# Side products one place up, with one more in the sampled part of a hybrid attention layer

## Chip, cores and metric

The kernel runs on one core of one Trainium2 chip. The metric is the device time of one execution, in microseconds (us); the median of several runs stands for a kernel. A profile is taken of one more execution.

## The reference, cut to what matters

Two layers of a decoder trunk, for 512 prompt tokens and 8 sampled sequences of 4 tokens with 2048 tokens of cached past, all float32. Per layer:

```
P = rmsnorm(x) @ w_in                       # q, k/v of three branches, gates, GLA q,k,v,r, merge gates
A = gates . (compressed attention, top-16 selected blocks, sliding window of 512)
B = gated linear attention(P) with per-head norm and swish gate
x += (sigmoid(gA) * (A @ w_pa) + sigmoid(gB) * (B @ w_pb)) @ w_out
x += (gelu(causal_dwconv3(h2 @ w_u)) * (h2 @ w_g)) @ w_down
```

The compressed branch turns the cached keys and values into 127 block keys and values per sequence, scores them, and the scores choose the blocks of the selected branch. The prompt and the samples share all weights.

## The kernel before

The program writes the instruction stream of each engine by hand, and the order on an engine is the order in the text. TensorE's stream of one layer is: query and key/value products; `turn` and `hidden` over 36 pieces of gathered cache rows (the compression); scores `sc` of the compressed keys, the last block `compressed(8)`, new-key scores `sn`, `knp`; the sampled part with two halves `hf` of four sequences each (window scores, window probabilities, window values; then the selected keys `turn_k` and `score_k`, probabilities `pt`, values `os`); the prompt's compressed part with four query tiles `qt` (`pc`, `pct`); 32 prompt units `j` (8 for each query tile: `score(j + 3)`, `turn(j)`, `values(j - 1)`); then linear attention, mixing, output and the feed-forward part.

A side product is a piece of the input projection that nothing needs yet. `SIDE_AT` (L199 to L211) says at which place which of them is issued: `("s", half, n)` in the sampled part, `("c", qt, n)` in the prompt's compressed part, `("u", j)` behind unit `j`. `qb0`, `qb1`, `kb0`, `kb1`, `rb00` to `rb11` and `ga0` to `ga7` are 16 matmuls of 128x128 weights on 272 columns (32 rows of the profile, as float32 takes two passes each). `vb0l`, `vb0h`, `vb1l`, `vb1h` are two token tiles of the value columns (L844), `vb0b` and `vb1b` the sampled tokens' (L854). VectorE's stream has a `side_copy` of the same place, which moves the result out of PSUM.

PSUM has eight banks. `POOLS` (L61) gives pairs of banks in turn: `T` has pairs 0-1 and 2-3, `S` pairs 4-5 and 6-7. `claim` makes TensorE wait until the user two claims back in the same pool is drained; `filled` and `drained` are the semaphores of a ticket. Side products take `T`, those behind units `S`, like the unit's scores.

The weights come through a ring of three slots. SyncE loads the next step of `WSTEPS` into a slot when the last product that read it is filled (`last_ticket`): `rb1` follows `vb0h`, `ma0` (with `ga0` and `ga1`) follows `vb1b`. GpSimd gathers the cached rows into four slots `XB`; the last block of the second half (`slc7`) takes the slot of its window rows and so waits for `ow1`, the window values of that half.

In the prompt units ScalarE keeps exponentials some units ahead:

```
ahead = j + 3 if j == 0 or ("u", j - 1) in SIDE_AT else j + 2
```

The forget gate's decay is computed in steps that are tied to units: on VectorE `DECAY_AT = {5: "x0", 9: "x1", 10: "abs", 13: "log", 14: "scan0", 15: "scan1", 16: "diff", 19: "q", 20: "k", 21: "kb", 22: "kd"}`, on ScalarE `DECAY_EXP_AT = {11: "ln", 17: "exp"}`.

Of the kernel before, what the change touches and what calls it, by code (L numbers as in the profile page):

```python
# [38 lines left out]
KC = D_MODEL // P  # L39
# [159 lines left out]
def side_steps():  # L199


    at = {("s", 0, 3): ("qb0",), ("s", 0, 2): ("qb1",), ("s", 0, 0): ("kb0",), ("s", 1, 1): ("kb1", "vb0b"), ("s", 1, 2): ("vb0l",),
          ("s", 1, 0): ("vb0h",), ("c", 0, 0): ("vb1l",), ("c", 0, 1): ("vb1h",), ("c", 1, 0): ("vb1b", "rb00"), ("c", 2, 0): ("rb01",),
          ("c", 3, 0): ("rb10",), ("c", 3, 1): ("rb11",)}
    units = QT * HEADS
    for j in range(units):
        for m in range(j * KC // units, (j + 1) * KC // units):
            at["u", j] = (f"ga{m}",)
    return at

SIDE_AT = side_steps()  # L211
# [23 lines left out]
def build(nc, S, ins, outs):  # L235
# [3 lines left out]
    with ctx:  # L239
# [551 lines left out]
        def _(pe):  # L791
# [90 lines left out]
            for l in range(DEPTH):  # L882
# [4 lines left out]
                s = wload("kv1")  # L887
# [6 lines left out]
                s = wload("kv2")  # L894
# [8 lines left out]
                s = wload("kv0")  # L903
# [6 lines left out]
                s = wload("gl")  # L910
# [75 lines left out]
                def side(place, pool="T"):  # L986

                    for name in SIDE_AT.get(place, ()):
# [8 lines left out]
                        else:  # L997
                            fm("T", name, s, P * int(name[-1]))

                pe.wait_ge(*S.at(pe, "qbd", 1))  # L1000
                pe.wait_ge(*S.drained(pe, "h7"))
                pe.wait_ge(*S.claim(pe, "T", "sc"))
                b = S.banks(pe, "sc")
                for i in range(NB):
                    bb = 32 * (i % 4)
# [22 lines left out]
                def window_scores(hf):  # L1028

                    s = xload(f"win{hf}")  # L1030
                    xw = XB[s].rearrange("p l c -> p (l c)").rearrange("p (b r c) -> p b r c", b=4, r=4)
                    for a in range(2):
                        pe.wait_ge(*S.claim(pe, "T", f"kw{hf}{a}"))
                        b = S.banks(pe, f"kw{hf}{a}")
                        for i in range(8):
                            mm = pe.transpose(PS[:, b + i // 4, P * (i % 4):P * (i % 4) + P], xw[:, 2 * a + i // 4, i % 4, 0:P], ident[:, :])
                        mm.then_inc(*S.fill(pe, f"kw{hf}{a}"))
                    pe.wait_ge(*S.claim(pe, "S", f"sw{hf}"))
                    b = S.banks(pe, f"sw{hf}")
                    for a in range(2):  # L1040
                        pe.wait_ge(*S.drained(pe, f"kw{hf}{a}"))
                    for b4 in range(4):
                        mm = pe.matmul(PS[32 * b4:32 * b4 + 32, b, :], qbd[:, 4 * hf + b4, :], KT[0][b4 // 2][:, b4 % 2, :],
                                       start=True, stop=True)
                    mm.then_inc(*S.fill(pe, f"sw{hf}"))


                def window_probabilities(hf):

                    pe.wait_ge(*S.at(pe, "es", 2 * hf + 1))  # L1050
                    pe.wait_ge(*S.claim(pe, "T", f"pw{hf}"))
                    b = S.banks(pe, f"pw{hf}")
                    for i in range(4):
                        pe.transpose(PS[:, b, P * i:P * i + P], zw[:, P * i:P * i + P], ident[:, :])
                    pe.transpose(PS[0:NS, b + 1, 0:P], zw[:, 512:512 + NS], ident[:, :]).then_inc(*S.fill(pe, f"pw{hf}"))
# [40 lines left out]
                for hf in range(2):  # L1096
                    if hf:
                        side(("s", hf, 1))
                        window_scores(hf)
                        window_probabilities(hf)  # L1100
                        window_values(hf)
                    side(("s", hf, 2))
# [44 lines left out]
                    for i in range(STRIDE):  # L1147
                        if i % 8 == 0:
                            pe.wait_ge(*S.drained(pe, f"pt{hf}{i // 8}"))
                        for b4 in range(4):  # L1150
                            bb = 32 * b4
                            s = xslot(f"slc{4 * hf + b4}")[0]
# [35 lines left out]
                units = [(qt, r, br) for qt in range(QT) for r in range(R) for br in range(2)]  # L1188
# [180 lines left out]
                for mm_ in range(4):  # L1369
                    s = wload(f"wo{mm_}")  # L1370
# [5 lines left out]
                for i in range(FFN // WCOLS):  # L1376
                    s = wload(f"u{i}")
# [75 lines left out]
        def _(act):  # L1453
# [4 lines left out]
            def run(out, in_, func, **kw):  # L1458
                return nc.scalar.activation(out, in_, func, **kw)  # L1459
# [25 lines left out]
            for l in range(DEPTH):  # L1485
# [193 lines left out]
                for t in range(5):  # L1679
                    nt = P if t < 4 else NS  # L1680
                    act.wait_ge(*S.filled(act, f"kd{t}"))
                    b = S.banks(act, f"kd{t}")
                    run(kdm[0:nt, t, :], PS[0:nt, b, 0:256], ACT.Copy).then_inc(*S.drain(act, f"kd{t}"))
                act.wait_ge(*S.drained(act, f"ga{KC - 2}"))
                act.wait_ge(*S.drained(act, f"ga{KC - 1}"))
                run(gaT[:, :, :], gaT[:, :, :], ACT.Sigmoid).then_inc(*S.inc(act, "merge_gate"))
# [80 lines left out]
        def _(dv):  # L1767
# [64 lines left out]
            for l in range(DEPTH):  # L1832
# [140 lines left out]
                def side_copy(place):  # L1973

                    for name in SIDE_AT.get(place, ()):
# [13 lines left out]
                            move = copy(two(dst[:, c, :]), pair2(b))  # L1989
                        move.then_inc(*S.drain(dv, name))  # L1990

                dv.wait_ge(*S.at(dv, "sc_root", 1))
                nc.vector.reciprocal(nr, nr).then_inc(*S.inc(dv, "dve_step"))
                dv.wait_ge(*S.last(dv, "dve_step"))
# [118 lines left out]
                for hf in range(2):  # L2113
                    if hf:
                        side_copy(("s", hf, 1))
                        window_scores(hf)
                    window_values(hf)
                    tt(selml[:, :, :], bc(selm[:, hf, 0:NSEL - 1].unsqueeze(1), [P, STRIDE, NSEL - 1]), bc(l_row[:, :].unsqueeze(2), [P, STRIDE, NSEL - 1]), ALU.add).then_inc(*S.inc(dv, "dve_step"))
                    dv.wait_ge(*S.last(dv, "dve_step"))
# [343 lines left out]
```

## Time and profile before

| | |
|---|---|
| median of three runs | 2481.9 us (2475.68 to 2482.9) |
| profiled execution | 2479.64 us, span 2477.9 us |
| mean granted clock of TensorE | 0.98 |
| TensorE busy | 2400.8 us, 97% of the span |
| VectorE, ScalarE busy | 808.3 us (33%), 540.0 us (22%) |
| HBM traffic | 98 GB/s over the span |

Times in the profile are microseconds from the start of the span. A row of a timeline has start, length, engine, line, operation, what is written and read, the count, and in brackets the idle time before it with what ended it. Matmuls overlap, so a row's length can reach a little into the next one. L1459, L1771, L1777 and L1780 are helpers of ScalarE and VectorE. A granted clock of 1.00 is 2.4 GHz, 0.50 is 1.2 GHz.

### The profile page before, as it was taken

To read this page: it belongs to the slowest core of one execution; us is meant where nothing else is said; L and a number is where in the kernel's file an instruction comes from. 1 tells how busy PE (TensorE), PEld (TensorE's weight loads), DVE (VectorE), ACT (ScalarE), POOL (GpSimd) and SP (SyncE) were. 2 spreads that over 40 slices of the span, in tenths; PEclk is the share of its full clock that TensorE was granted. 3 is DMA by queue.
4 is the path that set the end of the run, shared out by engine and by line. 5 is a ranking of instruction groups with operands and counts; after the bars stand their busy time and mean duration, and the time that the engine had idled before them with its cause. 6 is when DMAs were issued, how large, how long until landed. Compare 5 with 4: busy or idle time off the path is not lost.

```text
span 2477.9 us, 30964 instructions
## 1 busy us (share of the span) xinstructions
PE 2400.8 (97%) x13063; PEld 1930.4 (78%) x13063; DVE 808.3 (33%) x1893; ACT 540.0 (22%) x1091; POOL 105.3 (4%) x190
## 2 busy tenths in 40 slices
PE   8999899999999999999999998999999999999999
PEld 7787676668888888888887876866788888888887
DVE  4554335644124212110034543356441131212000
ACT  2253113541011111110013531145210111111000
POOL 4010000001000000000000100000010000000000
PEclk9998999999999999999999989999999999999999
DMA  6554511012222222212373534211122222222222
GB/s 215 183 194 171 218 52 52 19 34 90 85 71 68 68 68 69 82 50 70 76 261 128 208 142 187 69 35 35 37 88 80 76 68 68 69 68 76 62 70 71
DMA packets 186988, 237.55 MB, mean 96 GB/s; under 512 B 38047, under 2 KB 172704, under 8 KB 181984
## 3 DMA queue, kind: packets, MB, share of 16 engines
q1 hardware_dynamic: 175208, 133.11, 18.1%
q0 software_dynamic: 11200, 102.36, 10.9%
q8 instruction: 104, 1.70, 0.3%
q14 instruction: 32, 0.26, 0.0%
q10 hardware_dynamic: 444, 0.12, 0.0%
HBM read 222.76 MB, written 21.11 MB: 98 GB/s over the span
## 4 chain that ended last, share of the span: by engine, by line
PE 89%; DVE 5%; DMA 2%; ACT 2%; issue 1%; DVEq 0%; POOL 0%; SPq 0%; ACTq 0%; POOLq 0%
PE PS L822 50%; PE PS L1428 13%; PE PS L844 5%; PE PS L961 4%; PE PS L870 2%; DVE arena L1780 2%; PE PS L949 2%; DMA arena<-in_cache_kv_slc_dram,idx 2%; PE PS L1195 1%; ACT arena L1459 1%; PE PS L1206 1%; PE PS L441 1%; PE PS L1111 1%; DVE arena L1771 1%; PE PS L1153 1%
## 5 line engine op out<-in xcount | busy, mean ns | idle before, releaser
L822 PE MATMUL PS<-hT,ring 128*128 128x272 f32 x4352 | 1013.8, 395 | 3.2 <-DVE small L2201 3.1
L822 PEld LDWEIGHTS PS<-hT,ring 128*128 128x128 f32 x4352 | 828.2, 191 | 183.2 <-issue 12.9
L1459 ACT ACTIVATE arena<-PS 64x512 f32<-64x512 f32 (+13 forms) x481 | 240.4, 522 | 1243.3 <-PE PS L822 560.1
L1428 PE MATMUL PS<-arena,ring 128*128 128x272 f32 x1408 | 323.9, 393 | 1.9 <-DVEq L2416 1.9
L1428 PEld LDWEIGHTS PS<-arena,ring 128*128 128x128 f32 x1408 | 267.0, 190 | 57.4 <-DVEq L2416 2.7
L1780 DVE COPY arena<-PS 64x512 f32<-64x512 f32 (+4 forms) x201 | 142.7, 710 | 258.3 <-PE PS L949 100.3
L1771 DVE TENSOR_TENSOR arena<-PS,arena 128x544 f32<-128x544 f32 (+3 forms) x124 | 76.0, 624 | 400.7 <-PE PS L822 382.6
L822 PE MATMUL PS<-arena,ring 128*128 128x272 f32 x768 | 177.2, 393 | 3.1 <-DVE arena L1771 3.1
L822 PEld LDWEIGHTS PS<-arena,ring 128*128 128x128 f32 x768 | 145.8, 190 | 33.9 <-DVE arena L1771 4.0
L1777 DVE SCALAR_TENSOR_TENSOR arena<-arena,prm 128x32 f32<-128x32 f32 (+1 forms) x176 | 88.0, 500 | 248.8 <-ACT arena L1459 245.5
L1771 DVE TENSOR_TENSOR xT<-PS,xT 128x544 f32<-128x544 f32 x32 | 23.2, 725 | 388.6 <-PE PS L1428 305.7
L844 PE MATMUL PS<-ring,hT 128*128 128x256 f32 x640 | 144.5, 386 | 0.6 <-ACT qT L1459 0.6
L961 PE MATMUL PS<-arena 128*128 128x256 f32 (+1 forms) x576 | 135.9, 381 | 5.8 <-ACT arena L1459 3.7
L844 PEld LDWEIGHTS PS<-ring,hT 128*128 128x128 f32 x640 | 122.4, 193 | 22.8 <-issue 4.6
L961 PEld LDWEIGHTS PS<-arena 128*128 128x128 f32 x576 | 102.5, 196 | 23.4 <-issue 6.8
L1459 ACT ACTIVATE arena<-arena 128x544 f32<-128x544 f32 (+6 forms) x110 | 71.4, 673 | 114.4 <-DVE arena L1777 71.1
L1459 ACT ACTIVATE arena<-xT,prm 128x544 f32<-128x544 f32 x32 | 23.5, 745 | 267.2 <-DVE xT L1771 264.7
L1459 ACT ACTIVATE arena<-arena,small 128x128 f32<-128x128 f32 (+3 forms) x128 | 70.6, 556 | 35.3 <-DVE small L1777 34.8
L949 PE MATMUL PS<-ident,arena 128*128 128x128 f32 (+1 forms) x576 | 72.2, 268 | 0.6 <-DVE kv_kT L1780 0.6
L822 PE MATMUL PS<-qT,ring 128*128 128x272 f32 x256 | 71.4, 440 | 0.0
L949 PEld LDWEIGHTS PS<-ident,arena 128*128 128x128 f32 (+1 forms) x576 | 63.2, 140 | 7.5 <-issue 1.5
L822 PEld LDWEIGHTS PS<-qT,ring 128*128 128x128 f32 x256 | 53.9, 215 | 14.5 <-issue 2.1
(304 smaller groups left out, 1671.8 us busy)
## 6 DMA issues: line engine op xcount, KB each, us to landing
ring<-in_w_up_dram SPq DMA_DIRECT2D x88, 512.0 KB, 4.5
ring<-in_w_in_dram SPq DMA_DIRECT2D x68, 512.0 KB, 4.8
ring<-in_w_down_dram SPq DMA_DIRECT2D x32, 384.0 KB, 3.7
ring<-in_w_down_dram SPq DMA_DIRECT2D x32, 320.0 KB, 4.4
arena<-in_state_kv_win_dram POOLq DMA_DIRECT2D x4, 2048.0 KB, 15.7
ring<-in_w_out_dram SPq DMA_DIRECT2D x16, 512.0 KB, 4.1
out_dram<-in_state_kv_win_dram POOLq DMA_DIRECT2D x2, 4064.0 KB, 23.6
ring<-in_w_in_dram SPq DMA_DIRECT2D x16, 256.0 KB, 5.0
```

The source lines that it names most:

```text
L441: mm = pe.matmul(PS[HD * g:HD * g + HD, VBANKS[qt % 2], P * r:P * r + P], kv[:, t, 1 + br, P + HD * g:P + HD * g + HD], PTp[j % 2][:, g, P ...
L822: mm = pe.matmul(PS[0:m, b + a, 0:HALF], weight(k), rhs(k)[:, HALF * a:HALF * a + HALF], start=(k == 0), stop=(k == nk - 1))
L844: mm = pe.matmul(out, hT[:, k, P * t:P * t + nt], w[:, k, c0:c0 + n], start=(k == 0), stop=(k == KC - 1))
L870: mm = pe.matmul(PS[:, b + a, 0:HALF], w[:, k, P * i:P * i + P], raw[:, k, HALF * a:HALF * a + HALF], start=(k == 0), stop=(k == KC - 1))
L949: mm = pe.transpose(PS[:, b + r // 4, P * (r % 4):P * (r % 4) + n], XB[s][0:n, 8 * q + r, P * c:P * c + P], ident[0:n, 0:n])
L961: mm = pe.matmul(out, w1[:, c, 4 * q + pr, :, :], XT[j % 2][:, pr, :, 0:n], start=(q == 0 and pr == 0), stop=(q == 1 and pr == 3))
L1111: mm = pe.transpose(PS[:, b + i, P * m:P * m + P], XB[s][:, 4 * j + m, 0:P], ident[:, :])
L1428: mm = pe.matmul(PS[:, b + a, 0:HALF], w[:, k, :], aT[:, 11 * half + k, HALF * a:HALF * a + HALF], start=(half == 0 and k == 0), stop=(hal ...
L1459: return nc.scalar.activation(out, in_, func, **kw)
L1771: return nc.vector.tensor_tensor(out, a, b_, op)
L1777: return nc.vector.scalar_tensor_tensor(out=out, in0=a, scalar=s_, in1=b_, op0=op0, op1=op1)
L1780: return nc.vector.tensor_copy(out, a)
```

## The change

One more side product stands in the sampled part, and the others move one place up. `vb0l` is issued ahead of the compressed scores at the new place `("s", 0, 4)`; `vb0h` at the new place `("s", 1, 3)` between window scores and window probabilities of the second half; `vb1l`, `vb1h`, `vb1b` with `rb00`, `rb01`, `rb10`, `rb11` follow each one place earlier; place `("c", 0, 1)` is empty; `ga0` takes the last place of the prompt's compressed part, and the units have `ga1` to `ga7` behind units 4, 9, 13, 18, 22, 27 and 31 (before: `ga0` to `ga7` behind 3, 7, 11, 15, 19, 23, 27, 31). `sc` claims a pair of pool `S` where it claimed one of `T`. ScalarE also waits for `ga0` ahead of the sigmoid of the merge gates.

```
-    at = {("s", 0, 3): ("qb0",), ("s", 0, 2): ("qb1",), ("s", 0, 0): ("kb0",), ("s", 1, 1): ("kb1", "vb0b"), ("s", 1, 2): ("vb0l",),
-          ("s", 1, 0): ("vb0h",), ("c", 0, 0): ("vb1l",), ("c", 0, 1): ("vb1h",), ("c", 1, 0): ("vb1b", "rb00"), ("c", 2, 0): ("rb01",),
-          ("c", 3, 0): ("rb10",), ("c", 3, 1): ("rb11",)}
+    at = {("s", 0, 4): ("vb0l",), ("s", 0, 3): ("qb0",), ("s", 0, 2): ("qb1",), ("s", 0, 0): ("kb0",), ("s", 1, 1): ("kb1", "vb0b"),
+          ("s", 1, 3): ("vb0h",), ("s", 1, 2): ("vb1l",), ("s", 1, 0): ("vb1h",), ("c", 0, 0): ("vb1b", "rb00"), ("c", 1, 0): ("rb01",),
+          ("c", 2, 0): ("rb10",), ("c", 3, 0): ("rb11",), ("c", 3, 1): ("ga0",)}
     units = QT * HEADS
     for j in range(units):
-        for m in range(j * KC // units, (j + 1) * KC // units):
-            at["u", j] = (f"ga{m}",)
+        for m in range(j * (KC - 1) // units, (j + 1) * (KC - 1) // units):
+            at["u", j] = (f"ga{m + 1}",)
...
+                side(("s", 0, 4))
                 pe.wait_ge(*S.at(pe, "qbd", 1))
                 pe.wait_ge(*S.drained(pe, "h7"))
-                pe.wait_ge(*S.claim(pe, "T", "sc"))
+                pe.wait_ge(*S.claim(pe, "S", "sc"))
...
                         window_scores(hf)
+                        side(("s", hf, 3))
                         window_probabilities(hf)
...
+                act.wait_ge(*S.drained(act, "ga0"))
                 act.wait_ge(*S.drained(act, f"ga{KC - 2}"))
...
+                side_copy(("s", 0, 4))
                 dv.wait_ge(*S.at(dv, "sc_root", 1))
...
                         window_scores(hf)
+                        side_copy(("s", hf, 3))
                     window_values(hf)
```

## Rows read from the trace of the kernel before

**Rows 1.** The page: busy time of TensorE, and the chain by engine.

```profile
PE 2400.8 (97%) x13063; PEld 1930.4 (78%) x13063; DVE 808.3 (33%) x1893; ACT 540.0 (22%) x1091; POOL 105.3 (4%) x190
...
PE 89%; DVE 5%; DMA 2%; ACT 2%; issue 1%; DVEq 0%; POOL 0%; SPq 0%; ACTq 0%; POOLq 0%
```

**Rows 2.** Timeline of TensorE, compressed scores to window values of half 0.

```profile
216.16 1.08 PE L1006 MATMUL PS<-arena,qbd 128*32 128x127 f32 x16
...
224.69 1.97 PE L1036 MATMUL PS<-ident,arena 128*128 128x128 f32 x8 [1.11 <-DVE small L1771]
...
229.93 8.46 PE L822 MATMUL PS<-hT,ring 128*128 128x272 f32 x32
...
240.20 1.08 PE L1066 MATMUL PS<-arena 128*32 128x128 f32 x32
```

**Rows 3.** Timeline of ScalarE, ahead of the root of the compressed scores.

```profile
217.49 1.28 ACT L1459 ACT_TABLE_LOAD   x1
```

**Rows 4.** Timeline of VectorE, the last read of `sn`.

```profile
224.44 0.20 DVE L1771 TENSOR_TENSOR small<-PS,head_of 128x48 f32<-128x48 f32 x1
```

**Rows 5.** Timeline of TensorE, second window half to the last side product.

```profile
292.87 0.89 PE L1054 MATMUL PS<-ident,arena 128*128 128x128 f32 x4 [2.09 <-ACT arena L1459]
...
294.90 1.93 PE L1066 MATMUL PS<-arena 128*32 128x128 f32 x32 [0.93 <-ACT arena L1459]
...
297.34 8.45 PE L844 MATMUL PS<-ring,hT 128*128 128x256 f32 x32
...
308.91 1.53 PE L1111 MATMUL PS<-ident,arena 128*128 128x128 f32 x12 [1.67 <-DMA arena<-in_cache_kv_slc_dram,idx]
...
320.33 7.17 PE L844 MATMUL PS<-ring,hT 128*128 128x256 f32 x32
```

**Rows 6.** Transfers from 284.5 to 310; a ring load's size and us to landing.

```profile
DMA packets 1759, 9.91 MB, mean 389 GB/s; under 512 B 112, under 2 KB 1136, under 8 KB 1245
...
ring<-in_w_in_dram SPq DMA_DIRECT2D x2, 512.0 KB, 23.5
```

**Rows 7.** Windows: from:to, length, TensorE's busy time, granted clock, DMA share, GB/s.

```profile
211.00:231.50 20.50, 17.47 (x131) 0.51 0.29 108
396.00:402.00 6.00, 6.00 (x22) 0.50 0.01 3
444.00:448.00 4.00, 2.19 (x18) 1.00 0.00 0
```

**Rows 8.** Timeline of TensorE, prompt units of layer one; last row: layer two's `ga0`.

```profile
398.52 9.49 PE L822 MATMUL PS<-hT,ring 128*128 128x272 f32 x32
...
430.59 7.60 PE L822 MATMUL PS<-hT,ring 128*128 128x272 f32 x32
...
439.93 0.92 PE L1195 MATMUL PS<-kv_kT,qT 64*128 64x384 f32 x4
...
1623.23 9.82 PE L822 MATMUL PS<-hT,ring 128*128 128x272 f32 x32
```

**Rows 9.** Grouped waits of TensorE, 431 to 470: us in total, times, longest.

```profile
PE PS L822 <- DVE small L2201: 1.5, 2, 1.0
PE PS L1206 <- DVE arena L1774: 1.4, 2, 1.2
PE PS L1195 <- DVE small L2201: 0.9, 1, 0.9
```

**Rows 10.** Timeline of ScalarE at unit 11: first exponential of the gate, next unit's.

```profile
430.49 1.11 ACT L1459 ACTIVATE arena<-arena 128x1088 f32<-128x1088 f32 x1
...
435.34 0.51 ACT L1459 ACTIVATE arena<-arena,small 128x256 f32<-128x256 f32 x1
```

**Rows 11.** Timeline of VectorE: weighing of unit 13, logarithm step, maxima.

```profile
436.86 0.61 DVE L1774 TENSOR_SCALAR arena<-arena,small 128x256 f32<-128x256 f32 x2
...
438.87 1.28 DVE L1777 SCALAR_TENSOR_TENSOR arena<-arena 128x1088 f32<-128x1088 f32 x1
...
441.63 0.16 DVE L1777 SCALAR_TENSOR_TENSOR small<-small,slope_row 128x2 f32<-128x2 f32 x1
```

## Prediction

> **What bounds the kernel.** I read the page first. TensorE is busy in 97% of the span and carries 89% of the chain of work that ended last [rows 1]. So the sum of its own work and of its waits is the time, and the change leaves its work the same: the 22 products named in the table of side steps stay, the ring loads too. What can move is (a) TensorE's waits, 77 us in all (2477.9 less 2400.8), and (b) how much work it does at the lower of its two clocks. I therefore read the timeline of TensorE through the three stretches that the edit touches, in the first layer (the second shows the same rows 1225.1 us later): the compressed scores and first window half [rows 2], the second window half [rows 5], and the prompt units [rows 8]. Beside them I read ScalarE and VectorE [rows 3, 4, 10, 11], the transfers [rows 6], the granted clock [rows 7] and the grouped waits of TensorE in units 12 to 19 [rows 9]. The span is 2477.9; the profiled execution took 2479.6 and the three runs have a median of 2481.9, 2.3 above it. The sum is made against 2479.6, and 2.3 is added at the end.
>
> A full product of a side step takes 7.6 us at the full clock (`ga2`, 430.59) [rows 8], a two-tile `vb` product 7.17 [rows 5]; as one after the other they advance TensorE by 7.5 and 7.1.
>
> **Part A, `vb0l` ahead of the compressed scores.** The score product starts at 216.16 [rows 2] and ends near 218.05. ScalarE is in a table load from 217.49 to 218.77, and takes the root only behind it [rows 3]. Everything up to the second set of window transposes hangs on that root: the release of `sn` (224.44 plus 0.20) [rows 4], the transposes at 224.69 that waited 1.11 for it, their copy, the window scores, `qb0` at 229.93 [rows 2]. With `vb0l` in front the table load runs under it: +0.7 (positive is time saved). The chain itself gets no shorter, so the 0.5 and 1.1 of waits in it are not filled but stay as one longer wait: 7.1 of work are added ahead of the chain, not inside it.
>
> The clock: TensorE runs from 211 to 231.5 at the 1.2 GHz level (granted 0.51) after a series of small tiles [rows 7], and comes back only 1.7 us into `qb0`, whose time is 8.46 against 7.6 [rows 2, 8]. After the change `vb0l` is the first dense product in that low stretch. What such a product loses at the low level has four rows: 0.9 (`qb0`), 1.3 (`vb0l`, 8.45 against 7.17), 1.9 and 2.2 (`ga0` of the two layers, 9.49 and 9.82) [rows 2, 5, 8]. I take their middle, −1.5. The score product then runs at 2.4 GHz and takes about 1.0 instead of 1.9 (the value product of 32 matmuls shows the ratio: 1.08 and 1.93 [rows 2, 5]): +0.9. Then comes a wait of about 3 us for the chain: `sn` is released 5.9 after the scores (224.64 less 218.05 less 0.7), while TensorE, which at the low clock was through its short work 5.5 after them (224.69 less the wait of 1.11 [rows 2]), now needs about half. I expect the clock to fall again there, as TensorE's work became slow after a wait of 2.1 in the second window half [rows 5], so `qb0` pays its 0.9 as before. A = 0.7 + 0.9 − 1.5 = +0.1. Bounds: −1.5 (no gain at the scores, 2.2 lost), and +3.5 if the clock stays high: 1.6 less 0.9, plus 0.9 each for the transposes, the window scores and `qb0`. The moved bank claim of `sc` costs nothing: its pair was drained by `h7` before, and the claim behind it (`knp`) now needs `h8`, whose copies follow the root on ScalarE while TensorE still has three short groups of products in front of `knp`; uncovered it would be the root's own length, under 1 us.
>
> **Part B, `vb0h` between window scores 1 and their exponentials.** Before, TensorE waits 2.09 for ScalarE's exponential, then 0.93 for the copies, and its work after the first wait is slow [rows 5]: the value product takes 1.93 where the one of the first half took 1.08 [rows 2]. The next `vb0l` takes 8.45, and then there is a 1.67 wait for the last gathered block [rows 5]. That gather starts only when the value product is done, and lands at 308.9. So part of the filling is given back. From 284.5 to 310 the queues moved 9.91 MB at 389 GB/s, some 410 until they ran dry, and a ring load in two halves took 23.5 us to land, where its 1.05 MB alone would need 2.6 at that rate [rows 6]: the transfers are the bound of this stretch. Worked out: the window scores end at 290.8 (292.87 less 2.09); +7.1 for `vb0h`; transposes 0.7, wait 0.9, values 1.4 at the full clock give 301.0 instead of 297.4. `vb0h` ending at 297.9 frees the slot of `rb1`, whose 1.05 MB now enter the same stretch: at 410 GB/s 2.6 us. The backlog without the last gather (9.91 − 2.1 + 1.05 MB from 284.5) lasts to 306.1, and the 2.1 MB of the gather behind it to 311.3, 2.4 later than before. TensorE gets there at 309.6 and waits 1.7. B = 7.1 − 2.4 = +4.7. Bounds: the same 11.5 us from the value product to landing as before gives 312.5 and +3.6; a gather that runs 2 us faster gives +5.5.
>
> The Trainium skill ("DMA: Bandwidth & Descriptors", Issuing engines are not separate DMA queues) says that transfers of all queues share the same 16 engines and interleave. It speaks against this part, and the 23.5 us of the ring load agree. By the rule the load of `rb1` delays the gather (+4.7); if queues did not share, the gather would run alone and part B come to its upper bound (+5.5).
>
> The compressed part of the prompt loses one place (`c`, 0, 1) and stays full elsewhere, as each `pct` still has a product in front of it: 0. The 1.4 at `ost` stays.
>
> **Part C, the prompt units with seven products, not eight.** Side products now follow units 4, 9, 13, 18, 22, 27, 31 instead of every fourth. The steps of the forget gate keep their units. ScalarE's step at unit 11 (exponential, table load, logarithm, table load) runs from 430.49 to 435.34, and only then come the next exponentials, two of 0.5 for unit 13, done at 436.3 [rows 10]. Today `ga2` runs over it, 430.59 to 438.1 [rows 8]. Afterwards no product stands between units 9 and 13. In units 12 and 13 TensorE does scores 15, turn 12 and values 11 in 1.8 (438.1, the end of `ga2`, to 439.93) and scores 16 in 0.85 [rows 8], so it is at turn 13 at 433.2 in this frame. VectorE's weighing ends at 437.47 (436.86 plus 0.61) [rows 11]: a wait of 4.3. Then turn and values 1.2, and `ga3`, whose bank pair is freed by the maxima of unit 15, which follow the logarithm step: from 438.87 to 441.79 these are 2.9 us [rows 11], so 440.4, against TensorE's 438.7: 1.7. Behind the product VectorE still owes a scan and the difference, some 1.3 each like the first half of the logarithm step [rows 11], beside maxima and weighing: laid out unit by unit I count 0.8 at unit 17. The exponentials of the decay at unit 17 now lie under `ga4`. So 6.8 against the 3.8 (1.5 + 1.4 + 0.9) of waits that stand there today [rows 9]: −3.0.
>
> The clock: 6 us of waiting in 7.2 drop it, I expect, so `ga3` loses 1.5 by the same four rows (0.9 to 2.2). The low stretch of 396 to 402 [rows 7] now meets unit 4 before the first product: its 1.3 of small work take twice as long less what `ga1` saves by starting later, −0.6. C = −3.0 − 1.5 − 0.6 = −5.1. Bounds: −1.5 if TensorE reaches unit 13 two to three us later than in this frame and the clock holds, −7.4 with 2.2 twice.
>
> By the Trainium skill ("ScalarE: Activation LUTs", What ACT_TABLE_LOAD costs) a switch of tables is 1.28 us and a drain of 1.38. The rows show 1.28 and the next activation 0.02 later, so the measurement decides. By the page part A would save 2.1, not 0.7.
>
> **Sum.** Per layer 0.1 + 4.7 − 5.1 = −0.3; two layers −0.6; 2479.6 + 0.6 + 2.3 = 2482.5. No change beyond what a measurement of this kernel can tell (0.3%, 7.4 us).
>
> **Rivals.**
> 1. Faster, the clock: the low level is not entered in parts A and C. A +3.5, B +4.7, C −3.0: 5.2 a layer, 2471.5. For it: 1.8 us of idleness within 444 to 448 left the clock high, granted 1.00 [rows 7]. Against it: my waits are longer. 12%.
> 2. Faster, no stall: ScalarE is further ahead when unit 11 comes, so unit 13 does not wait. C is then −1, the layer +3.8, 2474. Against it: the number of exponentials ahead at unit 11 is written out and is the same as today. 8%.
> 3. Slower, one mechanism: `vb0l` runs wholly at 1.2 GHz. The low stretch lasted 20 us though TensorE was busy for 17.5 of 20.5 [rows 7]. It would lose 7.1 instead of 1.5, so the layer −5.9, 2494. It decides (beyond 0.3%) once `vb0l` loses more than 4.9. Against it: each of the four dense products came back within some 4 us. 20%.
> 4. The gather lands 11.5 after the value product as before: B +3.6, 2484.7, no change. 8%.
>
> The forecast itself has 52%, and its own range, from the unlike clock losses, is 2476 to 2489. Faster by over 0.3%: 0.12 + 0.08 and 0.01 of the forecast, 0.21. Slower: 0.20 and 0.02 of the forecast, 0.22. No change 0.57. The range takes in rivals 1 and 3, 2471 to 2495; what is left out is their far halves and the bounds beyond, less than 2 in 10.
>
> **What the changed profile would show.** A: the root follows the score product with no table load between, one wait of some 3 us ahead of the second window transposes, `vb0l` at 8 to 9.5 us. B: no wait for the exponential of the second half, the last wait for a gather still there at 1 to 3 us, values at about 1.1. C: a new wait of about 4 us at unit 13 on VectorE's weighing and about 1.7 ahead of the third product of the units; none at units 18 and 19. What would make it wrong: a clock that behaves otherwise than its four rows, or a second layer that differs from the first.

## The result and the profile after

| | before | after |
|---|---|---|
| median | 2480.27 us (2475.68 to 2482.9, 6 runs) | 2491.11 us (2488.84 to 2499.47, 6 runs) |
| ratio after to before | | 1.0051, 95% interval 1.0035 to 1.0068 |
| profiled execution, its span | 2479.64, 2477.9 us | 2495.65, 2493.9 us |
| TensorE busy, the rest of the span | 2400.8, 77.1 us | 2411.0, 82.9 us |
| mean granted clock | 0.980 | 0.975 |

The changed kernel is slower by 0.5%. The forecast's likeliest case was no change beyond 0.3%; the time lies inside the stated range of 2471 to 2495, but on the side that had 22%. The profiled execution is 4.5 us above its median; its parts are used below to find places, the medians to size them.

The matmuls are the same 13063. Of the 16.0 us that the span grew, 5.8 are waits and 10.2 are the same work done more slowly, as the page shows (compare [rows 1]):

```profile
PE 2411.0 (97%) x13063; PEld 1934.7 (78%) x13063; DVE 808.4 (32%) x1893; ACT 539.9 (22%) x1091; POOL 104.7 (4%) x190
...
PE 89%; DVE 5%; ACT 2%; DMA 2%; issue 1%; SPq 0%; DVEq 0%; POOLq 0%; ACTq 0%
```

I cut each layer at the starts of the same six groups of matmuls in both traces: first transposes of the compression, the products of half 0's compressed values (L1093, L1092 before), window scores 1, `ost` (the transposes of the sampled outputs), `vbf` (the small product behind the first unit scores), and the first product of linear attention. The length of each stretch, before and after, less the side products that were moved into or out of it (7.1 or 7.5 us each), is what the change costs there:

| stretch | before | after, layer 1 | after, layer 2 | work moved | cost by layer | forecast |
|---|---|---|---|---|---|---|
| part A, compression to half 0's compressed values | 133.2 | 139.0 | 142.5 | +7.1 | −1.3, +2.2 | −0.1 |
| to window scores 1 | 48.15 | 49.25 | 48.16 | 0 | +1.1, 0 | 0 |
| part B, to `ost` | 45.3 | 49.64 | 50.82 | +7.1 | −2.9, −1.5 | −4.7 |
| prompt's compressed part, to `vbf` | 54.51 | 49.37 | 49.38 | −6.7 | +1.6, +1.6 | 0 |
| part C, units and first mixing product | 153.8 | 155.12 | 155.10 | −7.5 | +8.9, +8.7 | +5.1 |

That is +7.3 and +11.0 before rounding; 2.3 came back outside the edit. So three terms missed in one direction: C cost 3.7 more a layer, B gave 2.5 less, and the compressed part was not free.

**Part A** after, timeline of TensorE (for [rows 2]), and of ScalarE (for [rows 3]):

```profile
214.15 8.25 PE L844 MATMUL PS<-ring,hT 128*128 128x256 f32 x32
222.34 0.64 PE L1007 MATMUL PS<-arena,qbd 128*32 128x127 f32 x16
...
229.38 1.34 PE L1037 MATMUL PS<-ident,arena 128*128 128x128 f32 x8 [3.21 <-DVE small L1774]
232.13 1.93 PE L1044 MATMUL PS<-arena,qbd 128*32 128x512 f32 x8 [1.41 <-DVE arena L1783]
233.99 9.03 PE L822 MATMUL PS<-hT,ring 128*128 128x272 f32 x32
...
1448.32 8.97 PE L844 MATMUL PS<-ring,hT 128*128 128x256 f32 x32
```

```profile
215.62 1.28 ACT L1461 ACT_TABLE_LOAD   x1
223.48 0.47 ACT L1461 ACTIVATE kbT<-PS,cols 128x254 f32<-128x254 f32 x1 [6.57 <-PE PS L1010]
```

The table load ran under `vb0l`, the root followed the scores, and the wait ahead of the second window transposes is 3.21, where about 3 was forecast. `vb0l` lost 1.1 and 1.8 (1.5 was taken). The clock fell again behind the wait, and `qb0` took 9.03.

**Part B** after (for [rows 5]); the last row is the same wait of the second layer:

```profile
295.44 1.06 PE L1044 MATMUL PS<-arena,qbd 128*32 128x512 f32 x8 [1.41 <-DVE arena L1783]
296.44 7.17 PE L844 MATMUL PS<-ring,hT 128*128 128x256 f32 x32
303.45 0.60 PE L1055 MATMUL PS<-ident,arena 128*128 128x128 f32 x4
...
305.08 1.08 PE L1067 MATMUL PS<-arena 128*32 128x128 f32 x32 [0.93 <-ACT arena L1461]
...
317.65 1.75 PE L1113 MATMUL PS<-ident,arena 128*128 128x128 f32 x12 [2.60 <-DMA arena<-in_cache_kv_slc_dram,idx]
319.70 1.97 PE L1113 MATMUL PS<-ident,arena 128*128 128x128 f32 x8 [0.30 <-DVE arena L1783]
...
1553.34 1.81 PE L1113 MATMUL PS<-ident,arena 128*128 128x128 f32 x12 [3.81 <-DMA arena<-in_cache_kv_slc_dram,idx]
```

The wait for the exponential (of the second half) is gone and the values take 1.08. But the gather is waited for 2.60 and 3.81, not 1.7, and the transposes behind that wait (eight in 1.97, where eight took 1.09 before) are at the low clock.

**Part C** after (for [rows 8, 9]): `gate_up` (the small product of the forget gate behind unit 3), the wait at unit 13, the third product, the two short waits at units 16 and 17, then the first mixing product, which took 7.57 before:

```profile
403.00 2.18 PE L1217 MATMUL PS<-lrT,gup 104*128 104x272 f32 x4
...
444.86 0.92 PE L1208 MATMUL PS<-ident,arena 128*128 128x128 f32 x4 [4.22 <-DVE arena L1777]
447.60 9.72 PE L822 MATMUL PS<-hT,ring 128*128 128x272 f32 x32 [0.77 <-DVE small L2206]
...
463.88 0.92 PE L1197 MATMUL PS<-kv_kT,qT 64*128 64x384 f32 x4 [0.28 <-DVE small L2206]
465.13 0.87 PE L1208 MATMUL PS<-ident,arena 128*128 128x128 f32 x6 [0.34 <-DVE arena L1777]
...
540.38 9.26 PE L822 MATMUL PS<-qT,ring 128*128 128x272 f32 x32
```

Windows of the changed kernel (from:to, length, TensorE's busy time, granted clock, DMA share, GB/s; for [rows 7]), the last the whole of part C:

```profile
398.00:409.00 11.00, 10.96 (x48) 0.62 0.01 2
444.00:452.00 8.00, 6.37 (x22) 0.57 0.01 3
537.00:545.00 8.00, 6.55 (x29) 0.79 0.42 131
394.45:549.57 155.12, 145.49 (x886) 0.93 0.11 28
```

and part C of the kernel before:

```profile
389.67:543.44 153.77, 146.44 (x918) 0.98 0.13 35
```

The last rows give the two halves of part C. Waits are 155.12 less 145.49, 9.6, against 7.3 before: +2.3, where +3.0 was forecast. The same matmuls less one product should be busy for 146.44 less 7.5, 138.9; they are busy for 145.5. So +6.6 is clock, where 2.1 was forecast. It doesn't hang on these two profiles. Experiments 2, 4 and 11 have part C as the kernel before, experiments 3 and 6 as the changed one. Single layers of one kind differ by up to 7 us, but the mean of the eight layers of the first kind, less 7.5, is 138.0, and that of the six of the second 144.7.

### The profile page after: what moved, and what is told of

Read it like the earlier page. It is cut to its first block, busy times and chain, and to the rows that moved or that the text cites. A ratio compares the mean times of both kernels' runs of the same rounds, so it can differ in the third digit from the quotient of the medians.

```text
span 2493.9 us, 30964 instructions
## 1 busy us (share of the span) xinstructions
PE 2411.0 (97%) x13063; PEld 1934.7 (78%) x13063; DVE 808.4 (32%) x1893; ACT 539.9 (22%) x1091; POOL 104.7 (4%) x190
## 4 chain that ended last, share of the span: by engine, by line
PE 89%; DVE 5%; ACT 2%; DMA 2%; issue 1%; SPq 0%; DVEq 0%; POOLq 0%; ACTq 0%
PE PS L822 50%; PE PS L1430 13%; PE PS L844 5%; PE PS L961 4%; PE PS L870 2%; DVE arena L1783 2%; PE PS L949 2%; PE PS L1197 1%; PE PS L1208 1%; PE PS L441 1%; ACT arena L1461 1%; PE PS L1113 1%; DMA arena<-in_cache_kv_slc_dram,idx 1%; DVE arena L1774 1%; DMA arena<-in_state_kv_win_dram 1%
## 5 line engine op out<-in xcount | busy, mean ns | idle before, releaser
L1208 PEld LDWEIGHTS PS<-ident,arena 128*128 128x128 f32 x320 | 34.5, 143 | 44.2 <-issue 24.0
```

The lines of the kernel that those rows point to most:

```text
L1208: mm = pe.transpose(PS[:, b, P * t:P * t + P], ex[j % SLOTS][:, g, P * t:P * t + P], ident[:, :])
```

## The experiments

Each ratio is against runs of the kernel before on the same chip; "us" is the ratio less one, times 2480. "Too long" is said of part C's busy time: it is what it exceeds that of the kernel before by, with 7.5 us taken off for the product that the units lack.

| kernel | median | ratio (95%) | us |
|---|---|---|---|
| changed kernel | 2491.11 | 1.0051 (1.0035 to 1.0068) | +12.6 |
| 1 changed, units as before | 2488.39 | 1.0026 (1.0011 to 1.0042) | +6.4 |
| 2 part B alone | 2473.23 | 0.9973 (0.9961 to 0.9984) | −6.7 |
| 3 part C alone | 2497.39 | 1.0061 (1.0041 to 1.0081) | +15.1 |
| 4 part A alone | 2482.73 | 1.0006 (0.9991 to 1.0022) | +1.5 |
| 5 changed, first products at 3, 11 | 2481.45 | 0.9998 (0.998 to 1.0015) | −0.5 |
| 6 changed, `rb1` loaded later | 2491.11 | 1.0042 (1.0026 to 1.0058) | +10.4 |
| 7 part B, first products at 1, 6 | 2475.71 | 0.9984 (0.9972 to 0.9995) | −4.0 |
| 8 changed, `rb1` later, products at 3, 7 | 2476.99 | 0.9981 (0.9965 to 0.9998) | −4.7 |
| 9 changed, forget gate earlier | 2491.07 | 1.0035 (1.0023 to 1.0048) | +8.7 |
| 10 before, first product at 4 | 2486.3 | 1.0024 (1.0011 to 1.0036) | +6.0 |
| 11 part B, `vb1b` early | 2469.99 | 0.9957 (0.994 to 0.9974) | −10.7 |
| 12 changed, first product at 3 | 2492.8 | 1.0048 (1.0028 to 1.0068) | +11.9 |

### 1. The changed kernel, its gate products of the units where they stood

```
-    for j in range(units):
-        for m in range(j * (KC - 1) // units, (j + 1) * (KC - 1) // units):
-            at["u", j] = (f"ga{m + 1}",)
+    for m, j in enumerate((7, 11, 15, 19, 23, 27, 31)):
+        at["u", j] = (f"ga{m + 1}",)
```

> The changed kernel with one edit: the seven gate products of the units stand behind units 7, 11, 15, 19, 23, 27 and 31, where seven of the eight stood before, so that a product covers ScalarE's gate step at unit 11 again. In the changed profile the units lost 7.2 us a layer against the moved 7.5 us of work. Theory (the gate step lost its cover and the clock fell behind the wait): the 4.2 us wait at unit 13 is gone, the third product of the units takes 7.6 and not 9.7, and the kernel is 4 to 7 us a layer faster than the changed one, 2477 to 2483. Rival (seven products are too few for the softmax chain wherever they stand): the wait moves to units 4 to 7, which now have no product, and the time stays at 2488 to 2493.

The wait of 4.2 is gone, and half of the loss with it by the ratios, whose intervals touch; the rest stayed. The median lies in the rival's range, but not for the rival's reason: waits in part C are 7.3 us, as before the change. Windows of this kernel:

```profile
400.00:405.00 5.00, 4.64 (x22) 0.63 0.00 2
405.00:410.00 5.00, 5.00 (x20) 0.50 0.00 0
410.00:415.00 5.00, 5.00 (x23) 0.50 0.01 3
415.00:420.00 5.00, 5.00 (x19) 0.50 0.00 2
```

With no product until unit 7, TensorE works through small matmuls at 1.2 GHz from 402.07 to 417.93 without one gap (busy 5.00 of 5.00), and comes back only in `ga1` (417.93, 9.47 us). No wait was needed here to hold the low clock. Part C is busy for 145.0 and 143.6, 6.1 and 4.5 too long by the same subtraction.

### 2. Only part B

```
                         window_scores(hf)
+                        side(("s", hf, 3))
                         window_probabilities(hf)
...
("s", 1, 3): ("vb0l",), ("s", 1, 2): ("vb0h",), ("s", 1, 0): ("vb1l",), ("c", 0, 0): ("vb1h",)
```

Place `("c", 0, 1)` stays empty and the units keep their eight products.

> The kernel before with one part: a product (vb0l) between window scores and exponentials of the second half, the following ones one place up as far as place c,0,1, which is left empty; nothing ahead of the compressed scores, units as before. Theory from the changed profile (5.0 and 5.4 us later at the selected scores for 7.1 of work added, less what a low clock costs afterwards): 1 to 2 us a layer faster than before, 2476 to 2479. Forecast on record: 4.7 a layer, 2471. Rival (the gather eats all of it): same as before within 1 us, or slower if the clock falls behind the longer gather wait.

Faster, −6.7: between the theory's range and the forecast on record. Its timeline of TensorE at the gather, then the first product behind `ost` and the first mixing product:

```profile
311.25 1.53 PE L1112 MATMUL PS<-ident,arena 128*128 128x128 f32 x12 [0.92 <-DMA arena<-in_cache_kv_slc_dram,idx]
313.30 1.09 PE L1112 MATMUL PS<-ident,arena 128*128 128x128 f32 x8 [0.51 <-DVE arena L1781]
...
338.83 8.83 PE L844 MATMUL PS<-ring,hT 128*128 128x256 f32 x32
...
529.69 9.26 PE L822 MATMUL PS<-qT,ring 128*128 128x272 f32 x32
```

The wait is 0.92, and the transposes behind it take 1.09. The stretch to `ost` grew by 1.35 and 2.05 for 7.1 of work: part B by itself gives 5.75 and 5.05. The following stretch gives 1.6 of it back, in `vb1h`, which takes 8.83 where such a product took 7.17. In this kernel `vb0h`, whose end starts the load of `rb1`, comes after the gather's start (302.63), not before.

### 3. Only part C

```
-          ("c", 3, 0): ("rb10",), ("c", 3, 1): ("rb11",)}
+          ("c", 3, 0): ("rb10",), ("c", 3, 1): ("rb11", "ga0")}
...
+            at["u", j] = (f"ga{m + 1}",)
```

The products stand behind units 4, 9, 13, 18, 22, 27 and 31.

> The kernel before with one part: ga0 behind rb11 between the first unit scores, seven gate products behind units 4, 9, 13, 18, 22, 27, 31; sampled part as before. Theory: the waits at unit 13 and the low clock behind them cost 4 to 7 us a layer: 2488 to 2495, so this part alone explains the whole loss. Rival: with the sampled part untouched the units lose no more than the forecast 5.1 less what ga0 fills: 2480 to 2486.

It costs 15.1, as much as the whole change and more; its median lies above both ranges. The wait at unit 13 is there with 4.22, and the first `gate_up` takes 2.18 as in the changed kernel. Part C alone makes the slowdown. The three parts run alone sum to −6.7 + 15.1 + 1.5 = +9.9, against +12.6 together, within their intervals (the place that is left empty, `("c", 0, 1)`, counts twice in this sum, as experiments 2 and 4 both have it).

### 4. Only part A

```
+                side(("s", 0, 4))
-                pe.wait_ge(*S.claim(pe, "T", "sc"))
+                pe.wait_ge(*S.claim(pe, "S", "sc"))
...
("s", 0, 4): ("vb0l",), ..., ("s", 1, 2): ("vb0h",), ("s", 1, 0): ("vb1l",), ("c", 0, 0): ("vb1h",)
```

> The kernel before with one part: vb0l ahead of the compressed scores, which claim the other pool; the following ones one place up as far as place c,0,1, left empty; units as before. The changed profile had this part 1.3 us a layer faster in the first layer and about 2 slower in the second, by where the clock fell. Theory (as forecast, +0.1 a layer): within 3 us of before, 2477 to 2483. Rival (rival 3 on record: the low clock stays through vb0l): over 5 a layer slower, 2490.

No change, as forecast (A = +0.1 saved a layer). The place `("c", 0, 1)` is empty here too.

### 5. The changed kernel with its first products at 3 and 11

```
+    for m, j in enumerate((3, 11, 15, 19, 23, 27, 31)):
```

> The changed kernel with its seven gate products behind units 3, 11, 15, 19, 23, 27 and 31: the one at 3 is kept, the one at 7 is dropped. The trace of the first experiment (products from unit 7 on) has the same waits in the units as before, yet units 0 to 7 run at the 1.2 GHz level until 1 us or so into the product behind unit 7. Theory (a dense product early in the units is what brings the clock back; the place at unit 3 is the one not to lose): 5 to 9 us faster than the first experiment, 2479 to 2483. Rival (the loss of one place costs the same wherever it is): 2486 to 2491.

The whole loss is gone, −0.5, as the theory had it. `ga1` now ends the low stretch early, and `ga2` runs over ScalarE's logarithm step, so there is no wait of 4.2 either. Part C is busy for 139.45 and 139.47, 0.5 too long where the changed kernel had 6.6:

```profile
398.48:546.30 147.82, 139.45 (x887) 0.98 0.12 29
```

Against the changed kernel five products stand elsewhere (4, 9, 13, 18, 22 became 3, 11, 15, 19, 23), so this run doesn't say which one mattered. Experiments 9, 10 and 12 take the first place and the stall apart; the other places were not tried by themselves.

### 6. The changed kernel with `rb1`'s load behind the gather

```
("s", 1, 3): ("vb1l",), ("s", 1, 2): ("vb1h",), ("s", 1, 0): ("vb0h",)
```

> The changed kernel with the order of three value products turned: vb1l between window scores and exponentials, vb1h behind the window values, vb0h ahead of the probabilities. Same places, same work; but the ring slot of rb1 is then freed after the last gather has landed, so its 1 MB load is out of the gather's way. Theory (the load shares the transfers with the gather): the gather wait goes from 2.6 and 3.8 to about 1, and the kernel is 2 to 3 us a layer faster than the changed one, 2485 to 2487. Rival (the gather lands a fixed 11 us after the window values, as before the change): wait and time as in the changed kernel, 2489 to 2493.

The gather answered as the theory of shared transfers has it: the wait for the last gathered block fell from 2.60 to 0.61, and the low clock behind it is gone (1.09 for eight transposes):

```profile
319.38 1.53 PE L1113 MATMUL PS<-ident,arena 128*128 128x128 f32 x12 [0.61 <-DMA arena<-in_cache_kv_slc_dram,idx]
321.43 1.09 PE L1113 MATMUL PS<-ident,arena 128*128 128x128 f32 x8 [0.51 <-DVE arena L1783]
```

The gather was issued at 311.07 and was used 8.3 us later, against 10.3 (307.35 to 317.65) in the changed kernel. In the kernel before it took 10.7 (298.25 to 308.91) with no load of `rb1` ahead of it; but there it started 8.5 us behind the start of window scores 1 and not 11.9, so more of the earlier transfers [rows 6] were still to come. The stretch to `ost` became 3.2 and 4.0 us shorter. The total did not follow: +10.4 against +12.6, with overlapping intervals, and a median above the 2485 to 2487 expected. In the profiled execution layer 1 gave it back in the units (busy 8.0 too long), layer 2 did not (0.9). So the effect of the load on the gather is shown where it acts, and its worth in the total is smaller than the spread that the clock makes.

### 7. Part B with the first unit products at 1 and 6

```
+    for m, j in enumerate((1, 6, 11, 15, 19, 23, 27, 31)):
```

The edit is made to the kernel of experiment 2.

> The second experiment (one product more in the second window half only, 2473) with gate products behind units 1, 6, 11, 15, 19, 23, 27 and 31 instead of 3, 7, 11 and on. Theory (the clock falls during the small tiles of units 0 to 3, so an earlier dense product avoids or ends it sooner): up to 3 us a layer faster, 2467 to 2473. Rival (five units without a product behind it let the softmax chain run dry, or the clock falls later instead): 2473 to 2479.

No gain over experiment 2 (−4.0 against −6.7, with overlapping intervals); the median is in the rival's range. A first product still earlier than 3 was worth nothing here.

### 8. Both mendings

```
("s", 1, 3): ("vb1l",), ("s", 1, 2): ("vb1h",), ("s", 1, 0): ("vb0h",)
...
+    for m, j in enumerate((3, 7, 11, 15, 19, 23, 31)):
```

> The changed kernel with the turned order of the sixth experiment and gate products behind units 3, 7, 11, 15, 19, 23 and 31, so that the place dropped is the one at unit 27, deep in the largest query tile, where no gate step is due. Theory (the loss of the change is made of these two things): 4 to 6 us of the ring and all the loss of the units come back, 2470 to 2478, faster than the kernel before. Rival (units 24 to 31 need their product as well, or the place ahead of the scores costs a low clock): 2480 to 2488.

Faster than the kernel before by 4.7, within the range of the theory, and 4.2 ahead of experiment 5 (their intervals overlap), from which it differs by the later load and by a product behind unit 7 instead of 27. It is not ahead of part B alone.

### 9. The changed kernel with the forget gate two units earlier

```
-GATE_UP_AT = {3: 0, 7: 1}
+GATE_UP_AT = {3: 0, 5: 1}
-DECAY_AT = {5: "x0", 9: "x1", 10: "abs", 13: "log", 14: "scan0", 15: "scan1", 16: "diff", ...
+DECAY_AT = {5: "x0", 7: "x1", 8: "abs", 11: "log", 12: "scan0", 13: "scan1", 14: "diff", ...
-DECAY_EXP_AT = {11: "ln", 17: "exp"}
+DECAY_EXP_AT = {9: "ln", 17: "exp"}
```

> The changed kernel with the steps of the forget gate moved up by two units (second gate_up behind unit 5 instead of 7, x1 at 7, abs at 8, ScalarE's logarithm step at 9, log, scans and difference at 11 to 14), so that ScalarE's step with its two table loads again runs under a full product, the one behind unit 9. The gate products stay where the change put them. It splits part C into its stall and its clock. If the stall at unit 13 and what follows it carry the loss, the waits at units 13 to 17 fall by about 5 us a layer, the clock stays high at 440 to 450, the layer gains 6 to 7 and the kernel comes to about 2478, the time of before. If the loss sits in the low clock ahead of the first gate product (398 to 409), that stays, the layer gains only the 2 to 3 of waits it has more than before and 1 to 2 of clock, and the time is 2484 to 2487.

The stall is gone: waits in part C are 7.3, what they were before. The low clock is not: busy 144.1 and 145.6, 5.1 and 6.5 too long. Windows of this kernel: the first two up to and into its `ga1` (409.76, 9.55 us), the third behind two waits of 1.62 and 0.42 at the new place of the steps, the fourth with a wait of 1.22 ahead of the third product, the last to the end of part C:

```profile
402.00:407.00 5.00, 5.00 (x29) 0.65 0.01 3
407.00:412.00 5.00, 5.00 (x17) 0.50 0.00 0
...
430.00:435.00 5.00, 5.00 (x21) 0.66 0.01 3
...
446.00:454.00 8.00, 6.78 (x35) 0.79 0.01 3
454.00:548.49 94.49, 92.60 (x628) 1.00 0.14 34
```

The median did not move (2491.07) and lies above both ranges; the ratios differ by 3.9 of 12.6 us, with overlapping intervals. Removing a wait of 4.2 in each layer bought less than its length, 8.4 in all: part of the waiting moved to the units named above, and low stretches came with it.

### 10. The kernel before with its first product at 4

```
+    for m, j in enumerate((4, 7, 11, 15, 19, 23, 27, 31)):
```

> The kernel before with one edit: its first gate product in the units stands behind unit 4 instead of unit 3. Nothing else moves, no wait is added. It prices one unit of the low clock ahead of the first product. By the prediction's term this costs 0.6 us a layer, 1.2 in all: no change, 2481 to 2482. If the low stretch grows out of proportion, since it also takes in the first gate_up and then holds through the small work of unit 4, it costs 2 to 4 a layer, 2485 to 2489. If the low stretch neither grows nor shrinks but the trace's variation between layers decides, the two layers of the profile will differ by several us.

One product, one unit later: +6.0, where the prediction's term for the clock there was 0.6 a layer. Of waits only one of 0.54 was added, in layer 1. In the profiled execution the two layers, the same instructions, went different ways. Layer 1 stays high throughout, layer 2 falls within the second of the windows shown:

```profile
390.00:395.00 5.00, 3.36 (x21) 1.00 0.62 208
395.00:400.00 5.00, 4.46 (x35) 1.00 0.00 0
400.00:405.00 5.00, 5.00 (x23) 1.00 0.01 3
...
1615.00:1620.00 5.00, 3.36 (x18) 1.00 0.67 210
1620.00:1625.00 5.00, 5.00 (x29) 0.63 0.00 2
1625.00:1630.00 5.00, 5.00 (x18) 0.50 0.00 0
1630.00:1635.00 5.00, 5.00 (x20) 0.84 0.02 3
```

Both have the same busy 3.36 in the first window. Part C is busy for 143.6 in one and 148.2 in the other: one entry into the low clock is worth 4.6 us. This execution took 2482.6; the twelve runs reach from 2481.39 (granted clock 0.978) to 2493.34 (0.972).

The profile doesn't show that the later place made the entry. Experiment 4, with the places of the kernel before, has the same pair of layers in part C:

```profile
391.95:547.26 155.31, 147.97 (x919) 0.97 0.13 35
1618.57:1769.22 150.65, 143.33 (x918) 1.00 0.13 36
```

So the cost of 6.0 stands on the twelve runs alone. That a later place makes the entry more frequent would fit them, and isn't shown.

### 11. Part B with `vb1b` in the empty place

```
-("c", 1, 0): ("vb1b", "rb00")
+("c", 0, 1): ("vb1b",), ("c", 1, 0): ("rb00",)
```

> The kernel of the second experiment of the first series (only the place in the second window half added, 2473.2) with the small sampled-token product vb1b moved up to the empty place of the first query tile of the compressed part. That kernel shows a low clock of about 1.5 us worth per layer at 345 to 350, behind the wait of 1.4 ahead of the sampled outputs' transpose, where one product fewer stands than before. If the missing product there is what costs it, 2470 to 2472; if the clock there answers to the wait alone, no change against 2473.

The fastest kernel of the study: 0.9957, faster than the kernel before by 10.7 and than the changed one by 21 us by the medians. The reason expected for it isn't shown, although the median agrees: the profile still has a low clock near this place (ten microseconds at a mean of 0.66), the stretch from `ost` to `vbf` is no shorter (50.75 and 49.07, against 49.02 and 49.00 in experiment 2), and its interval meets that of experiment 2.

```profile
335.00:345.00 10.00, 8.64 (x37) 0.66 0.31 99
```

### 12. The changed kernel with only its first product back at 3

```
+    for m, j in enumerate((3, 9, 13, 18, 22, 27, 31)):
```

> The changed kernel with one gate product of the units moved by one unit: the first stands behind unit 3 instead of 4, the others stay at 9, 13, 18, 22, 27 and 31, and so does the wait of 4.2 us at unit 13. The kernel with products at 3 and 11 was as fast as before; this one tells which of its two moves did that. If the place of the first product carries most of the loss and the wait at unit 13 only its own 4 us or so over both layers (what its removal gave), the time is 2483 to 2486. If the two places cost only together (a product at 11 is needed as well), it stays at 2488 to 2491. If the first product is the whole cause, 2480 to 2482.

The total did not move, +11.9, and the median lies above all three ranges, nearest to the one for "only together". The first `gate_up` is back at 1.08 (2.18 in the changed kernel), but the wait of 4.22 at unit 13 is there, and the stretch behind it is now longer:

```profile
398.00:408.00 10.00, 9.88 (x42) 0.66 0.01 2
440.00:455.00 15.00, 11.13 (x39) 0.66 0.01 2
456.00:546.96 90.96, 88.45 (x609) 1.00 0.14 35
...
322.52 1.10 PE L1112 MATMUL PS<-ident,arena 128*128 128x128 f32 x8 [0.51 <-DVE arena L1782]
```

The third product took 10.35, and behind it the clock stays high to the end of part C. Part C is busy for 142.9 and 143.1, 4.0 and 4.1 too long, against 6.6. The last row is the one behind the last gather: that was waited for 2.57, as in the changed kernel, yet the eight transposes took 1.10, at the full clock.

## Why the forecast missed

The time lies in the stated range only because the range took in the slower rival; the sum itself, no change, missed in three terms.

**Part A held in the main.** Table load under `vb0l`, root right behind the scores, a wait of 3.21, `vb0l` losing 1.1 and 1.8; alone it costs +1.5 us over both layers (interval from −2.2 to +5.5), forecast 0. `qb0` lost 1.4 at the low clock in the first layer, where 0.9 was taken. The release of `sn` comes 7.0 after the start of the scores (229.32 less 222.34) where it came 8.5 after it (224.64 less 216.16): 1.5 of the 1.6 worked out for table load and scores. Its layers came out at −1.3 and +2.2 in the profile, and the six layers of experiments 4 to 6, with the same instructions there, lie between −1.4 and +2.4.

**Part B: right mechanism, wait sized too small.** Forecast 4.7 saved a layer, measured 2.9 and 1.5. Step that failed: "waits 1.7" for the gather. It took 10.3 us from issue to use, and the wait was 2.60 and 3.81. Behind it came something that had no term: the clock fell (317 to 323). Up to `ost` TensorE was busy for 43.79 and 43.83 where experiment 2 shows 42.41, so 1.4 a layer went there. Without the load of `rb1` in front of the gather (first layers of experiments 2 and 6) the wait is 0.92 and 0.61, that low stretch is absent, and part B gives 5.05 to 5.75 (experiment 2), about its upper bound of 5.5. But the low stretch doesn't follow from the wait alone: it is absent in experiment 12, too, behind a wait of 2.57. The step that named the load of `rb1` as the disturber was right, with 8.3 against 10.3 us of the same gather. The Trainium skill ("DMA: Bandwidth & Descriptors", Issuing engines are not separate DMA queues) has DMAs of all issuing engines run on the same 16 engines and interleave; these numbers agree.

**The compressed part was not free.** Step that failed: "0", since each `pct` still has a product in front of it. It cost 1.6 in both layers: at 345 to 350 the small matmuls behind `ost`'s old wait of 1.40 and `vb1b` ran at the low clock, where before a dense product stood in `vb1b`'s place. That the missing dense product is the cause does not hold: experiment 2 has one in that place, and it costs the same 1.6 there (8.83 for 7.17). In experiment 12, with the changed kernel's order, the cost is absent (47.8 for the stretch); in other layers it is up to 3.3. Its cause stays open.

**Part C: the waits were right, the clock was not.** The wait at unit 13 was forecast at 4.3 and is 4.22; the next at 1.7 and is 0.77; the last at 0.8 and is 0.62. Together +3.0 forecast, +2.3 measured. Steps that failed: "`ga3` loses 1.5" and "−0.6" for the stretch ahead of `ga1`, 2.1 of clock in all; measured 6.6. They priced the dense product at the end of a low stretch and hardly what runs inside it: the first `gate_up` (2.18 for 1.08), the units' small tiles, `ga1`, `ga3` (9.72), and a third stretch that I hadn't looked for, at the first mixing product (9.26 for 7.57). The last isn't the work of the new places: experiment 2, with the places of before, has it in both layers, and experiments 1, 5, 9 and 12 have it in none.

**What the runs say of the cause.** Part C alone makes the loss (3), and by the busy times the loss is mostly clock. Within it neither the stall nor the place of the first product carries the loss alone. Taking away the stall (9) gives back 3.9 by the ratios, taking away the long way to the first product (12) gives 0.7, neither clear of the intervals; taking away both (5) gives back 13.1, which is clear. Experiment 5 differs in the places of three more products, and no run has both remedies without those. No loss of clock is seen at the later two (18, 22): in 9 and 12 the granted clock is 1.00 from the third product on to the end of part C. What the third product's place does, behind unit 13 right after the stall or behind 15, stays untested. The profiles share it out more evenly: of 8.8 a layer, 3.8 and 2.3 come back in 9, 2.7 and 2.4 in 12, 7.3 in 5. The rival theory, that the stall at unit 13 and its wait are the whole cost, falls: its removal left the median at 2491.07. The theory that the place of the first product is the whole cost falls with 12, though by itself it costs 6.0 in the kernel before (10). What stays open is why the two together cost more in the runs than their parts, if they do without the other places of experiment 5, and what decides, for the same instructions, whether a low stretch is entered.

**The rivals.** The fast clock (1) did not come: there are more low stretches, not fewer. That unit 13 doesn't wait (2) did not happen, the wait is 4.22; experiment 9 took it away and didn't bring the 2474 forecast for it. `vb0l` wholly at 1.2 GHz (3) did not happen (8.25 and 8.97 us), although its time, 2494, is the nearest of all: right side, wrong place. The gather with a fixed way of 11.5 (4) came out roughly in the changed kernel (11.2, from 306.44 to 317.65, and 12.4 in the second layer), and is refuted as a rule by experiment 2, where the way is 9.5 (from 301.7 to 311.25).

## What to carry to other kernels

Where TensorE is 97% busy, price a move of dense products by the stretches of small tiles that it leaves without one as well as by the waits it fills: here one entry into the low clock cost 4.6 us, and one unit's delay of a product 6.0 over two layers, while taking away a wait of 4.2 in each layer gave back some 3.9, within the noise. A product put into a real wait paid here (−6.7) when the transfer that is waited for next had no new load ahead of it. When a change bundles three moves, run each alone: here one part was worth −6.7, one nothing and one +15.1.

## What the runs showed of the hardware

TensorE stayed at 1.2 GHz through small matmuls without a gap, from 402.07 to 417.93, and rose only in the dense product behind them (experiment 1: three windows at busy 5.00 of 5.00 and granted 0.50). The same instructions in the two layers of one execution ran part C in 143.6 and 148.2 us of busy time (experiment 10; 148.0 and 143.3 in experiment 4), and runs of one kernel spread by 12 us with the granted clock between 0.978 and 0.972. So a single profile can't size such a change: twelve runs against 24 of the kernel before still leave 0.12% to either side (experiment 10).
